# The mLSTM decode state update, moved from TensorE's mix stage to VectorE and ScalarE in the MLP's up stage

## The diff under test

The matmuls, transposes and additions of `m_state` are taken out. The key columns, weighted, are formed once (`m_keys`) in a tile `kd`. In the MLP's up stage each block of eight chunks updates two of the 32 states (128 x 256): ScalarE multiplies the first value row by its key column, VectorE adds three more rows and then the decayed state. For this the value rows are written to a scratch in HBM and loaded back, broadcast to all 128 partitions, and the state is loaded a second time, two sequences a quarter. The mix stage loads state C only to be read by the queries.

```diff
+        kd = sb("kd", [P, MH * ND])
+        dw = sb("dw", [P, MH, 2 * ND])
...
+        Cst, Vst = [view(5760 + 1024 * j, MH, MDV) for j in range(2)], [view(at, DL, MH, MDV) for at in (7808, 14272)]
+        cnew = [view(11904 + MDV * j, MDV) for j in range(2)]
...
+        def state_at(q, i, skip, j):
+
+            h, b = i + skip % 4, 2 * (q + skip // 8) + j
+            return h, b, 8 * q + 8 * (skip // 8) + 2 * i + (2 * (skip % 4) + j)
...
-            beside[at + 2] += [("m_state", h, 0), ("m_square", h), ("m_den", h)]
-            beside[at + 3] += [("m_root", h), ("m_state", h, 1)]
+            beside[at + 2] += [("m_square", h), ("m_den", h)]
+            beside[at + 3].append(("m_root", h))
+            if h == 0:
+                beside[at + 3].append(("m_keys",))
...
-                    pe.wait_ge(sem["c_upd"], 8 * h)
+                    pe.wait_ge(sem["num_act"], h)
+                    pe.wait_ge(sem["num_dve"], 2 * h)
...
-                pe.wait_ge(sem["k4_ready"], h + 1)
-                for j in range(3):
-                    src = k[:, j * P:(j + 1) * P] if j < 2 else k4
-                    m = pe.transpose(M[2][:, j * P:(j + 1) * P], src, ident)
+                for j in range(2):
+                    m = pe.transpose(M[2][:, j * P:(j + 1) * P], k[:, j * P:(j + 1) * P], ident)
                 m.then_inc(sem["m_kT"], 1)
...
-                pe.wait_ge(sem["c_upd"], 8 * h + 8)
+                pe.wait_ge(sem["cp_out"], h + 1)
+                pe.wait_ge(sem["num_dve"], 2 * h + 2)
...
-            def m_state(h, r):
-                if r == 0:
-                    if h == 0:
-                        pe.wait_ge(sem["vm4_in"], 48)
-                    pe.wait_ge(sem["cp_out"], h + 1)
-                    pe.wait_ge(sem["num_act"], h + 1)
-                    pe.wait_ge(sem["num_dve"], 2 * h + 2)
-                for i in range(4):
-                    if r:
-                        pe.wait_ge(sem["c_upd"], 8 * h + i + 1)
-                    g = slice(32 * i, 32 * i + 32)
-                    mm(M[i][:, 0:VW], kwm[g, r, :], vm[g, 2, h, :]).then_inc(sem["m_cu"], 1)
...
+                    if n < 2:
+                        h, b, u = state_at(q, i, skip, n)
+                        if n == 0:
+                            act.wait_ge(sem["st_in"], q * 64 + (64 * (skip // 8) + 64))
+                        if not first:
+                            act.wait_ge(sem["c_upd"], u - 1)
+                        A(cnew[n], head(Vst[n][:, 0], h), scale=col(kd, ND * h + DL * b)).then_inc(sem["st_act"], 1)
...
-                for r in range(2):
-                    ts(kwm[:, r, :], M[2][:, 256:384], sm_(WM + 2 * h + r), MUL).then_inc(sem["kwm_ready"], 1)
-                    dve.wait_ge(sem["kwm_ready"], now("kwm_ready"))
...
-            def m_state(h, r):
-                u = 2 * h + r
-                s = u % 4
-                for i in range(4):
-                    b = 4 * r + i
-                    dve.wait_ge(sem["m_cu"], 8 * h + b + 1)
-                    stt(cring[:, s, i, :], cring[:, s, i, :],
-                        rb[h % 2][:, NT + DL * b + DL - 1:NT + DL * b + DL], M[i][:, 0:VW], MUL, ADD).then_inc(sem["c_upd"], 1)
-                    dve.wait_ge(sem["c_upd"], now("c_upd"))
-                to = sm_(NC_ + 4, 32).rearrange("p (b h) -> p b h", h=MH)[:, 4 * r:4 * r + 4, h]
-                copy(to, cring[:, s, :, MDV]).then_inc(sem["n_col"], 1)
-                dve.wait_ge(sem["n_col"], now("n_col"))
+            def m_keys():
+
+                dve.wait_ge(sem["dw_in"], 32)
+                dve.wait_ge(sem["conv_done"], 8)
+                stt(kd.rearrange("p (h t) -> p h t", h=MH), qk[:, MH:2 * MH, SEQ:NT], 0.5 * MDK ** -0.5, dw[:, :, 0:ND],
+                    MUL, MUL).then_inc(sem["dve_once"], 1)
+                dve.wait_ge(sem["dve_once"], now("kd_ready"))
...
+                tt(n, n, dw[:, :, 0:DB], ADD).then_inc(sem["dve_once"], 1)
+                dve.wait_ge(sem["dve_once"], now("n_state"))
...
+                    if n % 4 < 2:
+                        j = n // 4
+                        h, b, u = state_at(q, i, skip, j)
+                        if n % 4 == 0:
+                            dve.wait_ge(sem["st_act"], u + 1)
+                            steps = (1, 2)
+                        else:
+                            steps = (3, 0)
+                        for l in steps:
+                            if l:
+                                stt(cnew[j], head(Vst[j][:, l], h), col(kd, ND * h + DL * b + l), cnew[j], MUL,
+                                    ADD).then_inc(sem["dve_step"], 1)
+                                dve.wait_ge(sem["dve_step"], now())
+                            else:
+                                stt(head(Cst[j], h), head(Cst[j], h), col(dwf, 2 * ND * h + DL * b + (ND + DL - 1)), cnew[j],
+                                    MUL, ADD).then_inc(sem["c_upd"], 1)
+                                dve.wait_ge(sem["c_upd"], now("c_upd"))
...
+                pool.wait_ge(sem["qin_ready"], 2 * h + 2)
+                if h + 2 < MH:
+                    row_load(h + 2)
+                pool.wait_ge(sem["m_num"], 3 * h + 3)
+                if h + 2 < MH:
+                    c_load(2 * h + 4)
+                    c_load(2 * h + 5)
+                else:
+                    kt = slice(0, 7) if h == 2 else slice(7, KT)
+                    move(xT[:, kt, :], ins["xT"][:, kt, :], sem["x_back"][h - 2])
...
+            def state_load(q):
+
+                for j in range(2):
+                    b = 2 * q + j
+                    move(Vst[j], bass.AP(v_scr.tensor, b * DL * MH * MDV, [[0, P], [1, DL * MH * MDV]]), sem["st_in"])
+                if q:
+                    pool.wait_ge(sem["c_out"], 32 * q)
+                for j in range(2):
+                    move(Cst[j], ins["state_C"][0, 2 * q + j].rearrange("h k v -> k h v"), sem["st_in"])
+
+            state_load(0)
...
+            for q in range(4):
+                pool.wait_ge(sem["c_upd"], 8 * (q + 1))
+                for j in range(2):
+                    move(outs["s_C"][0, 2 * q + j].rearrange("h k v -> k h v"), Cst[j], sem["c_out"])
+                if q < 3:
+                    state_load(q + 1)
```

More of the change, by code:

```diff
@@ L196 @@
 SIGNALS = """
-a_hi a_lo act_once act_step av_mm c_upd chunk_split chunk_used kgain_in conv_done
+a_hi a_lo act_once act_step av_mm c_upd dw_in st_act st_in v_scr_out chunk_split chunk_used kgain_in conv_done
 conv_sig conv_y conv_y0 cp_dma cp_out cst_in par_in dve_once dve_step expo_ready ffn_hi ffn_lo h_fin hi_done
-kd_in km_in kw_ready kwm_ready k4_ready vm4_in ms_sum rows_scr_out emx_out m_cp m_cu m_num m_hT m_hi m_kT m_lo num_act num_dve
-m_root m_s r_ready hn_ready h_ss n0_in qin_ready mem_hi mem_lo memkv_out mix_hi mix_lo n_col o_gate pe_once pm_ready pn_out
+kd_in km_in kw_ready c_out ms_sum rows_scr_out emx_out m_cp m_num m_hT m_hi m_kT m_lo num_act num_dve
+m_root m_s r_ready hn_ready h_ss n0_in qin_ready mem_hi mem_lo memkv_out mix_hi mix_lo o_gate pe_once pm_ready pn_out
 pool_step prob prob_T pw_out k_normed k_rt k_sq k_ss q_sq q_ss q_rt q_rT rs_root rstd_new sc_mm tdec_in sq_step sq_sum ss_all
@@ L205 @@
 """
-SLOT_SIGNALS = dict(x_back=2, raw_ready=4, c_in=4, c_out=4, bt_in=2, rb_in=2, vdec_in=2, mv_in=4, mem_in=4, x_in=4, mtok_in=2, xtok_in=3)
+SLOT_SIGNALS = dict(x_back=2, raw_ready=4, c_in=4, bt_in=2, rb_in=2, vdec_in=2, mv_in=4, mem_in=4, x_in=4, mtok_in=2, xtok_in=3)
 ONCE = dict(
@@ L214 @@
     dve_once=dict(eps_ready=1, wg_split=3, diag_ready=3, rstd_x=1, g_nz=1, g_exps=1, kdup_out=2, vtok_out=2, vrev_out=1,
-                  gcols_out=5, rm_ready=1, memk_ready=8, qd_ready=4, qr_ready=3, d_max=1, dprob=1, dpn_out=1, da_lo=4, vm_ones=2, xd_max=1,
+                  gcols_out=4, rm_ready=1, memk_ready=8, qd_ready=4, qr_ready=3, d_max=1, dprob=1, dpn_out=1, da_lo=4, vm_ones=2, kd_ready=1, n_state=1, xd_max=1,
                   xd_prob=1, od_dve=1))
@@ L282, in layer_kernel @@
         nsq = sb("nsq", [P, NT])
-        rows = sb("rows", [MH, 608])
+        rows = sb("rows", [MH, 640])
         stash = sb("stash", [P, 8, 27])
+        kd = sb("kd", [P, MH * ND])
+        dw = sb("dw", [P, MH, 2 * ND])
         arena = sb("arena", [P, ARENA])
@@ L321, in layer_kernel @@
         pm, pmd = view(MT, 416), view(MT + 416, P, parts=32)
-        k4, kw, kwm = view(MT + 544, 4 * ND), view(MT + 672, 2, P), view(MT + 928, 2, P)
+        kw = view(MT + 672, 2, P)
         qzm, hn, hx = view(MT + 1184, DB * 32), view(MT + 1440, 3, VW), view(MT + 2211, 2, NT)
@@ L338, in layer_kernel @@
         ur, us = view(4608, 2, NT), view(5184, 2, NT)
+        Cst, Vst = [view(5760 + 1024 * j, MH, MDV) for j in range(2)], [view(at, DL, MH, MDV) for at in (7808, 14272)]
+        cnew = [view(11904 + MDV * j, MDV) for j in range(2)]
         EPSC, TINY, SSM, RM, KSS, MX, NM, SD, ES, SM = 0, 1, 4, 6, 8, 16, 20, 24, 28, 32
         SSX, EMX, SSQ, DD, U, QR, XR = 115, 120, 132, 135, 138, 144, 176
```

(107 more changed lines are left out.)

## The program it belongs to

```python
def step(carry, inp):
    C, n, m = carry
    qc, kc, vc, ic, fc = inp
    ...
    num = (w_inter[..., None] * jnp.einsum('bhtd,bhde->bhte', qc, C)
           + jnp.einsum('bhts,bhse->bhte', s, vc))
    ...
    decay = jnp.exp(b[..., -1] + m - m_new)
    w_state = jnp.exp(b[..., -1:] - b + ic - m_new[..., None])
    kw = kc * w_state[..., None]
    C_new = decay[..., None, None] * C + jnp.einsum('bhsd,bhse->bhde', kw, vc)
    n_new = decay[..., None] * n + jnp.sum(kw, axis=2)
    return (C_new, n_new, m_new), h
...
u = rms_norm(x, p['norm_ffn']) @ p['w_up']
x = x + jnp.square(jax.nn.relu(u)) @ p['w_down']
```

## Baseline

| what | before |
|---|---|
| time, median of 3 runs | 1349.22 us (1348.2 to 1349.96) |
| span of the profiled execution | 1346.6 us |
| TensorE busy | 1327.3 us (99%) |
| VectorE busy | 822.6 us (61%) |
| ScalarE busy | 621.4 us (46%) |
| GpSimd busy | 99.2 us (7%) |
| DMA moved | 251.87 MB, mean 187 GB/s |
| TensorE's share of the chain of waits that ended last | 87% |

### One profiled run, no edit

The page is one execution under the profiler, slowest core; times in us unless marked ns, Lnnn a source line. Parts: engine busy times, 40 slices in busy tenths (PEclk is TensorE's granted clock), DMA queues, the critical chain, the costliest instruction groups (busy, mean ns, idle before and its releaser), DMA issues.

```text
span 1346.6 us, 27266 instructions
## 1 busy us (share of the span) xinstructions
PE 1327.3 (99%) x10213; PEld 1300.1 (97%) x10213; DVE 822.6 (61%) x1240; ACT 621.4 (46%) x889; POOL 99.2 (7%) x140
## 2 busy tenths in 40 slices
PE   7999999999999999999999999999999999999999
PEld 7998989988999989999999999999999999999999
DVE  7767888888756469655444556444556444565443
ACT  7674666666534457434333434333343333344331
POOL 0031001111513203000000000000000000000000
PEclk9999999999999999999999999999999999999999
DMA  9687445674955964554545454554554554544543
GB/s 381 256 229 254 134 141 185 193 229 163 375 174 157 292 223 145 186 180 159 173 159 169 156 171 154 175 171 158 169 157 154 178 165 164 165 161 165 172 161 128
DMA packets 75420, 251.87 MB, mean 187 GB/s; under 512 B 8348, under 2 KB 17392, under 8 KB 74704
## 3 DMA queue, kind: packets, MB, share of 16 engines
q1 hardware_dynamic: 59184, 215.49, 48.0%
q0 software_dynamic: 15888, 35.07, 8.3%
q10 hardware_dynamic: 288, 0.48, 0.1%
HBM read 238.00 MB, written 13.63 MB: 187 GB/s over the span
## 4 chain that ended last, share of the span: by engine, by line
PE 87%; DVE 6%; ACT 3%; DMA 2%; issue 2%; SPq 0%; ACTq 0%; DVEq 0%
PE g L521 82%; PE m L521 4%; DMA raw<-in_stream 2%; ACT arena L997 2%; DVE wlo L1482 1%; DVE arena L1468 1%; ACT whi L1015 1%; DVE arena L1465 1%; DVE b_lo L1468 0%; DMA arena<-in_memT 0%; DVE a_lo L1468 0%; DVE small L1748 0%; PE m L746 0%; DVE arena L1461 0%; ACT b_hi L997 0%
## 5 line engine op out<-in xcount | busy, mean ns | idle before, releaser
L1482 DVE TENSOR_TENSOR wlo<-raw,whi 128x1024 fp32r<-128x1024 f32 x388 | 474.3, 1232 | 361.7 <-ACT whi L1015 350.1
L1015 ACT ACTIVATE whi<-raw 128x1024 fp32r<-128x1024 f32 x388 | 408.1, 1060 | 473.6 <-PE g L521 444.3
L521 PE MATMUL g<-a_hi,whi 128*128 128x288 f32 x1632 | 354.9, 299 | 0.9 <-ACT a_hi L997 0.9
L521 PE MATMUL g<-a_lo,whi 128*128 128x288 f32 x1632 | 349.4, 295 | 0.0
L521 PE MATMUL g<-a_hi,wlo 128*128 128x288 f32 x1632 | 348.2, 295 | 0.0
L521 PE MATMUL g<-b_hi,whi 128*128 128x288 f32 x1344 | 289.1, 297 | 1.6 <-DVE arena L1465 1.5
L521 PE MATMUL g<-b_lo,whi 128*128 128x288 f32 x1344 | 287.8, 295 | 0.0
L521 PE MATMUL g<-b_hi,wlo 128*128 128x288 f32 x1344 | 287.0, 295 | 0.0
L521 PEld LDWEIGHTS g<-a_hi,whi 128*128 128x128 f32 x1632 | 260.7, 188 | 7.0 <-issue 4.0
L521 PEld LDWEIGHTS g<-a_hi,wlo 128*128 128x128 f32 x1632 | 261.6, 187 | 0.0
L521 PEld LDWEIGHTS g<-a_lo,whi 128*128 128x128 f32 x1632 | 261.5, 188 | 0.0
(11 more groups left out here) (181 smaller groups left out, 698.3 us busy)
## 6 DMA issues: line engine op xcount, KB each, us to landing
raw<-in_stream SPq DMA_DIRECT2D x388, 512.0 KB, 3.5
arena<-in_state_C POOLq DMA_DIRECT2D x8, 512.0 KB, 6.1
out_s_C<-arena POOLq DMA_DIRECT2D x8, 512.0 KB, 3.5
arena<-in_kdT POOLq DMA_DIRECT2D x8, 512.0 KB, 14.7
arena<-in_cache_mem_v POOLq DMA_DIRECT2D x8, 512.0 KB, 8.9
arena<-in_xT SPq DMA_DIRECT2D x4, 576.0 KB, 8.4
arena<-in_memT SPq DMA_DIRECT2D x4, 512.0 KB, 7.2
arena<-in_x_prompt SPq DMA_DIRECT2D x2, 1024.0 KB, 9.8
```

What stands on the lines that cost most here:

```text
L521: return pe.matmul(out, lhsT, rhs, start=start, stop=stop, skip_group_check=True)
L1015: act.activation(whi[:, s], raw[:, s], ACT.Copy).then_inc(sem["hi_done"], 1)
L1482: dve.tensor_tensor(wlo[:, s], raw[:, s], f32(whi[:, s]), SUB).then_inc(sem["chunk_split"], 1)
```

## Forecast, written ahead of the run

The prediction took TensorE to bound the kernel on both sides of the move. From 1349.2 us it took 6.3 us of freed TensorE time and added 0.5 us for a stall: 1343.4 us, between 1340.5 and 1349.5 us.

## On the chip

New time over old: 0.9943, so faster.

The change makes the kernel faster: 1341.13 us (1340.4 to 1341.21, 4 runs) against 1348.71 us of the kernel before (4 runs, three of them those of the table above), a ratio of 0.9943 with a 95% interval of 0.9931 to 0.9955. The profiled execution took 1341.2 us, its span is 1339.4 us. From the page of the kernel after: busy time, share and instructions of each engine, GB/s in 40 slices, the costliest of the new groups, and the DMA issues that carry the state.

The account below looks back on a forecast made before the run.

Parts of the forecast that it names:

- eight groups of state matmuls at 0.73 us with four transposes at 0.13 us: Mix stage: removing the groups frees 5.8 us of TensorE and removing the transposes 0.5 us, 6.3 us in all.
- VectorE's lighter mix stage: Mix stage: taking work off VectorE gains nothing, since TensorE shows no idle time there.
- The eight added VectorE operations per block: MLP up blocks: some 3.7 us of VectorE work in eight chunks of 3.2 us, absorbed behind splits three chunks ahead.
- the 457 ns: MLP up blocks: each added 128x256 VectorE operation takes less than the 457 ns of a 128x288 one.
- The first load of value rows and states: Cross-attention's output projection: 5.2 MB more in about 28 us makes 325 GB/s; 0.5 us allowed for a small stall.
- The worst case: First load some 20 us late, TensorE stands 10 us, kernel at 1353 us; chance of slower 0.13.
- the bound on both sides: TensorE bounds the kernel both where the work leaves, the mix stage, and where it lands, the MLP.
- the load's term: Output projection: the +0.5 us allowed in the sum for a small stall from the first load.

## Review

### Why the prediction was right, and where it was short

The prediction gave 1343.4 us and a range of 1340.5 to 1349.5; the kernel took 1341.13 us, and 1348.71 us before. The main cause of the gain is the one it named: TensorE's own time for the state matmuls in the mix stage. With those matmuls alone put back into the changed kernel, feeding nothing, the time was 1348.74 us, so the whole gain was gone, 6.60 us of it in the mix stage itself. The rest of the gain, 1.2 to 1.5 us in the cross-attention's output projection, was not foreseen; that it came in the direction of the gain was luck.

- **TensorE bounds the mix stage, and eight groups of state matmuls at 0.73 us with four transposes at 0.13 us free 6.3 us.** Right in kind, short in size. The mix stage, from its first chunk to the end of its last, went from 94.58 to 87.51 us, 7.07 us. A group costs 0.82 us: the 0.73 us before the next chunk was read, but the next chunk itself also starts more slowly behind a group of small matmuls (0.37 us from its first pair to its second instead of 0.27). The transposes are 0.11 us each. Eight times 0.82 and four times 0.11 make 7.0 us.
- **VectorE's lighter mix stage adds nothing.** Right: with the matmuls put back but VectorE's 32 additions still gone, the mix stage took 94.10 us, 0.48 us less than before, and the transposes account for that.
- **The eight added VectorE operations per block are absorbed.** Right to the hundredth: the MLP takes 790.29 us from chunk 136 to chunk 384 before, after, and with the update left out. An operation takes 481 ns, over the 457 ns that the prediction took for a bound. That figure came from an operation of another kind; the additions that the change takes out, 128x257 with a column as factor, already took 482 ns in the kernel before.
- **The first load of value rows and states, 5.2 MB beside the weight stream in the 28 us of the output projection, costs about 0.5 us.** Its own cost was guessed well: with GpSimd's additions in that stage, of 576 columns each, cut to 32 in both kernels, the output projection took 26.80 us with the load and 26.47 without, 0.33 us. The worst case, a load 20 us late and 10 us of standing, did not come: the last part landed 19.3 us after it was issued and 12 us before ScalarE first used it.
- **What the sum left out** is that the output projection is not bound by TensorE throughout before the change, though the prediction began with TensorE as the bound on both sides. The window of the kernel before already showed TensorE pausing, busy 25.66 of 28 us, with VectorE at 24.87. VectorE sets the pace of three chunks, because its second low-part operation of a chunk takes 1.57 us instead of 0.52 when a GpSimd addition has begun before it; TensorE's chunks take 3.97, 4.28 and 4.27 us there, and 3.19 each with the additions cut short. In both profiles of the changed kernel the load makes weight chunks land late, ScalarE comes 0.25 us or more later to the squares that release GpSimd, and in two chunks GpSimd starts about 0.07 us behind VectorE instead of 0.2 us ahead. The output projection takes 28.02 and 28.28 us instead of 29.51. So the load's term had the wrong sign as well as a wrong size: +0.5 us was allowed, and the stage was 1.5 and 1.2 us shorter. The runs show it to be a matter of order and not of the load alone: without the load the changed kernel had 29.50 us there, a load of the same size in the kernel before changed nothing (1348.8 us), and the changed kernel with the matmuls put back, which has the load too, also kept 29.49 us. Why the first late chunk lands 1.5 to 1.8 us into the stage in the changed kernel, and 0.05 to 0.50 us in the other two that have the load, is open.
- **The sum of the stages and the times.** In the profiles the two stages together gave 8.56 us, while the times differ by 7.58. In the profiled execution 1.49 us of it went back ahead of the mix stage, where the kernels measured here differ by up to 1.6 us; for the executions without a profile the difference is not traced.

That GpSimd's additions cause the slowdown was tested: with them cut to 32 columns in the kernel before, VectorE's operation took 0.52 us in all chunks but the first (0.59) and the kernel 1346.04 us, 2.6 us less. The Trainium skill's page "SBUF — State Buffer", section "Who interferes with whom", states that a VectorE instruction with two SBUF inputs contends with a GpSimd instruction that reads SBUF, that the one that comes second waits, and that one with at most one SBUF input, outside the 2-port modes, does not contend. The traces agree on all three: 1.57 instead of 0.52 us when VectorE is second, 1.75 instead of 1.47 us when GpSimd is, and the usual 0.45 us each for the VectorE additions that read a PSUM bank (TensorE's output memory) during the same GpSimd instruction.

### What to carry to other kernels

Where one engine runs without a pause, as TensorE did in this mix stage, small work on it costs its full length and here 0.10 us in the instruction behind it; so read its price from start to start across the group and include the instruction behind it. Moving such work to engines that are half idle was free here, where it stands behind chunks that are already split ahead: 49 us more of busy time, on VectorE and ScalarE together, bought 7 us of TensorE. And look for the stages in which the main engine is not full before adding a load there: what the load delays may reorder two other engines, here to the good and by luck.

### What was not expected of the hardware

A group of four matmuls of 32 rows in four row groups costs the chunk behind it 0.10 us beyond its own 0.73. VectorE's second low-part operation and a GpSimd addition, when they meet, cost whichever came second: VectorE 1.05 us when it was second (1.57 against 0.52), GpSimd 0.28 us (1.75 against 1.47), so the order of the two, by 0.07 us, was worth 1.2 to 1.5 us to the stage, more than the 0.33 us that the 5.2 MB of transfers cost beside them.

In both profiled executions of the change TensorE's granted clock fell, between 132 and 140 us, to the lower of its two levels: the mean of that window is 0.79 instead of 1.00, which is (1 - 0.79) x 8 / 0.5 = 3.4 us at half speed. In the first of them TensorE had waited for VectorE for 0.68 and 0.87 us just before; the kernel before has waits of 0.69 and 0.87 us there and kept 1.00 in its profile. In both, the two chunks that it covers took 1.55 us longer than in the kernel before. Other kernels here, the kernel before among them, show a mean clock below 1 in some executions too, so it is not put down to the change.
